# First layer: eight modulation units ahead of the in-projection, three steps from the table of places, 32-row extra rounds

## The chip, the cores and the metric

One core of a Trainium2 chip runs the whole program in one launch. The metric is device time in microseconds. TensorE (PE) does matrix products, PEld is its weight load, VectorE (DVE) elementwise work, ScalarE (ACT) activations and copies, GpSimd (POOL) a few operations and the indirect transfers; SyncE (SP) issues most transfers. Each engine keeps its own program order, and they meet at semaphores.

## What is computed

Two layers over 256 latent and 256 context tokens of width 1024. Each layer has a mixing half and a mixture of experts, both behind a modulated norm. Cut to what matters:

```python
for l in range(2):
    sh1, sc1, gt1, sh2, sc2, gt2 = split(silu(c) @ w_mod[l] + b_mod[l], 6)   # same for c_ctx
    hx = rms_norm(x, g_norm1[l]) * (1 + sc1) + sh1                           # hc from ctx
    zx = hx @ w_in[l]                      # q, k, v | Hyena 3x256 | Conformer 2x256 | 3x1024 gates
    x = x + gt1 * branch_merge(zx, attention, lp)      # Hyena filter: sin FFN, decay, FFT
    hx2 = rms_norm(x, g_norm2[l]) * (1 + sc2) + sh2
    x = x + gt2 * moe(hx2)                 # 16 experts, 2 per token: (silu(t@g) * (t@u)) @ d
```

The context tokens take the same path in layer 0; in layer 1 only their keys and values are needed.

## The kernel before

**Units.** Weights of the mixing half come in units of 1 MB. `UnitOrder` lists them: "mod" j (256 columns of the 24 blocks of w_mod), "in" j (256 columns of w_in, two output tiles), the gates, the projections and "out". Layer 0 has `UnitOrder(16, 1, 0)`: sixteen mod units first, then each of the eight in-units followed by one mod unit. `issue` is the order in which SyncE loads them and `buffer` where each lands: `stage` 0 to 2 in turn, the units 3 to 8 of layer 0 in six spare megabytes. A load waits until the unit that held the buffer before is used: a mod unit by TensorE (`zr`), any other by its split.

**Splits.** Every unit but mod is split for precision: ScalarE writes `whi` from the staged unit, VectorE the remainder `wlo`. `ahead` says at which unit a split is done; at an in-unit it is that of the next one, at the last unit before the gates it is that of gate_5. Three products (h_hi with whi, h_lo with whi, h_hi with wlo) make one term.

**A mod unit** is eight small products into a bank, a copy to `modrow` by ScalarE, and two 2-column products a unit later that add to the columns in bank 7 (`modcol`). At unit 23 the columns of 23 are made at once.

**The normed input.** For each of eight tiles VectorE writes `hn`, ScalarE `hm` in two halves and `h_hi`, VectorE `h_lo`. Layer 0 makes one tile at each of the mod units 8 to 15 (`H_SLOT`). The Hyena filter of layer 0 is made between the first units: two sines with their arguments at units 1 to 4, the taps at 4, the total at 6.

**Experts.** After routing, tokens are scattered by expert rank into `x_rows` in memory. The plan fixes the steps (27 in layer 0, 18 in layer 1), each of 64 or 32 rows of one expert. For a step TensorE makes the transposed columns (`step_columns`), gate and up (`gate_up`), a turn and `down`; VectorE copies `xg`, `gu_sb` and makes `act_a`; ScalarE does silu, `yrow` and its output transfers. The columns come from rows loaded back (`xpick`, eight transposes), except for the first `PICKED[l]` steps: those come from the resident rows `trow` by a product with a 0/1 table `pick` that VectorE builds from the places. TensorE's order is gate_up(s), columns(s+1), down(s-1), turn(s). Weights have two slots of six 1 MB pieces; the first expert's fourth piece, and all behind it on SyncE, waits for the first rows to be loaded back (`xload0`). What overflows the plan is done in rounds of `C` = 64 rows, counted on the chip, at least one per layer.

In layer 0 ScalarE issues, at step 1, the loads of the next layer's filter, which land on `trow`, so it first waits until the picked columns are made (`xT_mm` at `PICKED`). The 42 transfers that zero `x_rows` and `y_rows` go out in pairs, one pair with each unit's load from in_1 on.

Of the kernel before, what the change touches and what calls it, by code (L numbers as in the profile page):

```python
# [8 lines left out]
C = 64  # L9
PICKED = (1, 3)  # L10
# [6 lines left out]
class ExpertPlan:  # L17


    def __init__(self, caps, order, tokens, experts):  # L20
# [3 lines left out]
        self.extra = 2 * tokens // C + 1  # L24
# [124 lines left out]
def hybrid_backbone(nc, A, out):  # L149
# [17 lines left out]
    ROWS = -(-max(p.extra_base + (p.extra + 1) * C for p in plans) // P) * P  # L167
# [23 lines left out]
    class UnitOrder:  # L191
# [4 lines left out]
        def __init__(self, mods_first, mods_each, lead):  # L196
# [20 lines left out]
            if lead == 0:  # L217
                self.ahead[self.at["in", 0] - 2].append(0)
# [6 lines left out]
            self.issue = list(range(self.count))  # L225
            self.buffer = [n % RING for n in range(self.count)]
            if lead == 0:

                self.buffer[RING:3 * RING] = [4 + i for i in range(2 * RING)]
            if lead:  # L230

                self.issue = [self.at["in", 0], self.at["in", 1]]
                for j in range(8):
                    self.issue += [self.at["mod", j0 + mods_each * j + i] for i in range(mods_each)]
                    if j < 6:
                        self.issue.append(self.at["in", j + 2])
                self.issue += range(self.first_gate, self.count)
                for n, (kind, j) in enumerate(units):
                    if kind == "in":
                        self.buffer[n] = j % 2  # L240
                    elif kind == "mod":
                        self.buffer[n] = 2 + j % 2
                    else:
                        self.buffer[n] = (n - self.first_gate) % RING
# [16 lines left out]
    orders = [UnitOrder(16, 1, 0)] + [UnitOrder(LEAD, 2, LEAD) for l in range(1, DEPTH)]  # L261
# [27 lines left out]
    with ctx:  # L289
# [127 lines left out]
        extra_f = at_byte("extra_f", [P, NO], f32, R9 + 6 * K + 768)  # L417
        rank_i = at_byte("rank_i", [1, NE], i32, R9 + 6 * K + 864)
        extra_i = at_byte("extra_i", [1, NO], i32, R9 + 6 * K + 928)
# [91 lines left out]
        def _(sp):  # L511
# [3 lines left out]
            for l in range(DEPTH):  # L515
# [22 lines left out]
                for i, n in enumerate(order.issue):  # L538
# [9 lines left out]
                    if l == 0 and at["in", 1] <= n < at["in", 1] + ROWS // P:  # L548
                        b = n - at["in", 1]
                        load("all", "rows_zeroed", x_rows[b * P:(b + 1) * P, :], A["c_zero"])  # L550
                        load("all", "rows_zeroed", y_rows[b * P:(b + 1) * P, :], A["c_zero"])
# [114 lines left out]
        def _(act):  # L666
# [8 lines left out]
            for l in range(DEPTH):  # L675
# [8 lines left out]
                H_SLOT = at["mod", 8] if l == 0 else -KT - 1  # L684
# [96 lines left out]
                for n, (kind, j) in enumerate(units):  # L781
                    m = first_tile[n]
                    if l > 0 and n == at["in", 0]:
                        for i in range(KT, 2 * KT):
                            input_half(i)
                    for p in ahead[n]:
# [9 lines left out]
                    if l == 0 and n in (2, 4):  # L796
                        sine(n // 2 - 1)
# [169 lines left out]
                places = [(row, w) for z, use, fill, row, w in plan.steps] + [(plan.extra_base, C)]  # L967
# [64 lines left out]
                with act.Fori(0, count) as i:  # L1032
                    s = i + STEPS
                    act.wait_ge(S("xT_mm"), s + 1)
                    act.dma_start(xpick[:, LAST % XR, :], x_rows[bass.ds(i * C + plan.extra_base + C, C), :]).then_inc(S(f"xload{LAST % XR}"), 16)
                    act.wait_ge(S("act_a"), s)
                    silu(s, C)
                    act.wait_ge(S("used15"), i + plan.uses[1] + 1)
                    act.wait_ge(S("y_out"), s * 64)
                    y_out(s, bass.ds(i * C + plan.extra_base, C), C)  # L1040
# [41 lines left out]
        def _(dve):  # L1082
# [15 lines left out]
            for l in range(DEPTH):  # L1098
# [8 lines left out]
                H_SLOT = at["mod", 8] if l == 0 else -KT - 1  # L1107
# [127 lines left out]
                for n, (kind, j) in enumerate(units):  # L1235
# [9 lines left out]
                    if n == H_SLOT:  # L1245
                        modulation(0, 8, l)
                        dve.sem_inc(S("mod_done"), 1)
                    if 0 <= n - H_SLOT < KT:

                        normalized(n - H_SLOT)  # L1250
# [3 lines left out]
                    if l == 0 and n in (1, 3):  # L1254
# [951 lines left out]
```

## Time and profile before

| | us |
|---|---|
| median of three runs | 1553.96 |
| lowest, highest | 1551.78, 1555.87 |
| the profiled execution | 1553.43 |
| its span, first to last instruction | 1551.6 |
| PE busy (share of the span) | 1316.7 (85%) |
| DVE, ACT busy | 606.0 (39%), 411.3 (27%) |
| mean granted clock of TensorE | 0.906 |

A share of busy time is a mean over stages. The mixing half of layer 0 ends near 510 us, its expert steps run from 558 to 876 and the extra round to 895; layer 1 follows. A timeline row gives start and length in us, engine, line, operation, output and inputs, count, and in brackets the idle time before it and what ended it. A granted clock of 1.00 is 2.4 GHz, 0.50 is 1.2 GHz. Products in f32 are recorded twice each, so 32 of them are 64 records.

### The profile page before, as it was taken

The numbers are of one execution on the slowest core, as the hardware profiler recorded it, in microseconds if no ns is written. First come the engines' busy times: TensorE is split into PE (matmuls) and PEld (weight loads), VectorE is DVE, ScalarE is ACT, GpSimd is POOL, SyncE is SP. The second block draws the span as 40 slices with busy tenths as digits, with TensorE's granted clock in tenths as the row PEclk, the third lists the DMA queues.
The fourth block names the chain that finished last, engine by engine and source line by source line (L and its number), as shares of the span: only waits on it lengthen the run. The fifth ranks groups of instructions, "written<-read, shape, count | busy, mean of one in ns | idle before, by whom it ended". The sixth has DMA issues, their size and how long they took to land.

```text
span 1551.6 us, 19850 instructions
## 1 busy us (share of the span) xinstructions
PE 1316.7 (85%) x8062; PEld 823.7 (53%) x8062; DVE 606.0 (39%) x1068; ACT 411.3 (27%) x643; POOL 116.8 (8%) x111
## 2 busy tenths in 40 slices
PE   3889999899999898999989837988799569777883
PEld 1477777787776453333333336877698335222331
DVE  0445567685461611121121154658766421010112
ACT  1432236452341401001000035336545300000000
POOL 0000000000040010000000020029502010000000
PEclk9889999999999779899999977989999758778897
DMA  9675754212211599779997935862333099999894
GB/s 384 243 282 227 301 234 174 82 55 82 109 56 52 218 343 387 274 297 369 369 382 277 366 135 204 322 238 106 129 143 111 0 381 403 400 404 398 350 415 168
DMA packets 64079, 382.83 MB, mean 247 GB/s; under 512 B 9552, under 2 KB 14228, under 8 KB 24532
## 3 DMA queue, kind: packets, MB, share of 16 engines
q1 hardware_dynamic: 45120, 339.76, 55.9%
q10 hardware_dynamic: 14772, 24.88, 4.9%
q0 software_dynamic: 4096, 16.91, 3.0%
q8 instruction: 64, 1.05, 0.3%
q14 instruction: 27, 0.22, 0.0%
HBM read 360.15 MB, written 43.38 MB: 260 GB/s over the span
## 4 chain that ended last, share of the span: by engine, by line
issue 43%; PE 36%; DVE 9%; ACT 4%; DMA 4%; POOL 3%; ACTq 0%; POOLq 0%; DVEq 0%; SPq 0%
PE bank L1719 9%; PE bank L1720 8%; PE bank L1721 8%; PE bank L1727 2%; POOL m_lo L636 2%; PE bank L1685 1%; DMA hrow_d<-in_hy_bias 1%; ACT L670 1%; DMA stage<-in_in 1%; DVE wlo L1087 1%; PE bank L1984 1%; POOL x_rows L650 1%; DMA yg<-y_rows,rowid 1%; PE bank L1896 1%; DVE conv L1093 1%
## 5 line engine op out<-in xcount | busy, mean ns | idle before, releaser
L2070 PE MATMUL bank<-wexp,xg 128*64 128x512 f32 (+1 forms) x1504 | 300.9, 658 | 66.2 <-DMA wexp<-in_expert 63.1
L1719 PE MATMUL bank<-h_hi,whi 128*128 128x512 f32 (+1 forms) x640 | 227.6, 356 | 6.6 <-DVE h_lo L1087 5.5
L1720 PE MATMUL bank<-h_lo,whi 128*128 128x512 f32 (+1 forms) x640 | 221.0, 345 | 0.0
L1721 PE MATMUL bank<-h_hi,wlo 128*128 128x512 f32 (+1 forms) x640 | 220.6, 345 | 0.0
L2070 PEld LDWEIGHTS bank<-wexp,xg 128*64 128x64 f32 (+1 forms) x1504 | 80.3, 132 | 247.2 <-issue 159.2
L1087 DVE TENSOR_TENSOR wlo<-stage,whi 128x2048 fp32r<-128x2048 f32 x56 | 132.3, 2370 | 65.5 <-ACT whi L670 64.3
L2085 PE MATMUL bank<-wexp,act_a 128*32 128x256 f32 (+1 forms) x1056 | 148.3, 502 | 6.2 <-DVE act_a L1087 6.2
L670 ACT ACTIVATE yrow<-bank 128x512 f32<-128x512 f32 (+1 forms) x47 | 24.0, 511 | 446.1 <-PE bank L2085 379.0
L1719 PEld LDWEIGHTS bank<-h_hi,whi 128*128 128x128 f32 x640 | 125.0, 195 | 28.0 <-DVE h_lo L1087 7.5
L1600 DVE COPY gu_sb<-bank 128x512 f32<-128x512 f32 x47 | 32.5, 692 | 262.6 <-PE bank L2070 262.6
L1720 PEld LDWEIGHTS bank<-h_lo,whi 128*128 128x128 f32 x640 | 125.5, 196 | 13.4 <-issue 0.5
L1721 PEld LDWEIGHTS bank<-h_hi,wlo 128*128 128x128 f32 x640 | 125.1, 196 | 13.7
L670 ACT ACTIVATE whi<-stage 128x2048 fp32r<-128x2048 f32 x56 | 107.0, 1912 | 87.8 <-DMA stage<-in_in 44.7
L1087 DVE TENSOR_TENSOR act_a<-act_s,bank 128x256 f32<-128x256 f32 (+1 forms) x47 | 17.3, 367 | 230.2 <-ACT act_s L670 230.2
L2085 PEld LDWEIGHTS bank<-wexp,act_a 128*32 128x32 f32 (+1 forms) x1056 | 49.6, 127 | 74.9 <-issue 55.0
L658 POOL DMA_INDIRECT yg<-y_rows,rowid x12 | 13.4, 1116 | 626.1 <-DVEq L1644 623.1
L670 ACT ACT_TABLE_LOAD x45 | 57.7, 1283 | 7.2 <-issue 6.4
L1093 DVE SCALAR_TENSOR_TENSOR conv<-glu,vec,conv 128x512 f32<-128x512 f32 (+1 forms) x90 | 57.5, 686 | 0.9
L670 ACT ACTIVATE act_s<-bank 128x256 f32<-128x256 f32 (+1 forms) x47 | 16.0, 340 | 151.7 <-issue 89.7
L1727 PE MATMUL bank<-stage,cst 128*32 128x256 f32 x416 | 33.2, 444 | 25.4 <-DMA vec<-in_vec 14.5
L1719 PE MATMUL bank<-m_hi,whi 128*128 128x512 f32 (+1 forms) x128 | 45.2, 353 | 4.2 <-POOL m_lo L636 4.1
L1685 PEld LDWEIGHTS bank<-tables,xpick 64*128 64x128 f32 (+1 forms) x344 | 26.4, 147 | 38.2 <-issue 38.2
(281 smaller groups left out, 1706.3 us busy)
## 6 DMA issues: line engine op xcount, KB each, us to landing
wexp<-in_expert SPq DMA_DIRECT2D x192, 1024.0 KB, 15.6
stage<-in_in SPq DMA_DIRECT2D x40, 1024.0 KB, 4.9
stage<-in_mod SPq DMA_DIRECT2D x26, 1024.0 KB, 7.3
spare<-in_mod SPq DMA_DIRECT2D x14, 1024.0 KB, 18.2
x_rows<-in_c_zero SPq DMA_DIRECT2D x21, 512.0 KB, 7.4
y_rows<-in_c_zero SPq DMA_DIRECT2D x21, 512.0 KB, 9.0
stage<-in_out SPq DMA_DIRECT2D x8, 1024.0 KB, 4.9
raw<-in_mod SPq DMA_DIRECT2D x8, 1024.0 KB, 6.9
```

The source lines that it names most:

```text
L636: nc.gpsimd.tensor_tensor(m_lo[:, t, 0:T], merged[:, t, 0:T], m_hi[:, t, 0:T].bitcast(f32), SUB).then_inc(S("m_lo"), 1)
L670: return nc.scalar.activation(out_, in_, f, **kw)
L1087: return V.tensor_tensor(o, x, y, op)
L1093: return V.scalar_tensor_tensor(out=o, in0=x, scalar=s, in1=y, op0=op0, op1=op1)
L1600: V.tensor_copy(gu_sb[:, :], bank[0][:, :]).then_inc(S("gu_sb"), 1)
L1685: return nc.tensor.transpose(o, i, ident[0:n, 0:n])
L1719: MM(o, w[0], x_[0], start=start, stop=False)
L1720: MM(o, w[0], x_[1], start=False, stop=False)
L1721: return MM(o, w[1], x_[0], start=False, stop=stop)
L1727: ins = MM(o[g:g + 32, 0:UW], cst[:, k, :], w[:, k, :], start=(k < 4), stop=(k >= 4))
L2070: ins = MM(bank[0][g * w:(g + 1) * w, :], x_[:, 2 * j + k, :], wexp[:, z, j, c], start=(first_ == 0), stop=(last_ == 0))
L2085: ins = MM(bank[3][h * w:(h + 1) * w, 0:8 * w], a_[:, kk, :], wexp[:, z, 4 + j, c], start=(kk == 0), stop=(kk == 3))
```

## The change

Four things in layer 0, and one in both layers. The order becomes `UnitOrder(8, 2, 0)`: eight mod units first, then two after each in-unit; in-units all land in stage 0, mod 0 to 5 in the spare megabytes, later mod units in stage 1 and 2 in turn, gates again in 0 to 2 in turn. The eight tiles of the normed input are made in one go at in_0; the filter's pieces and the zero transfers move to other units. The wait for `xload0` ahead of the first expert's fourth piece is gone. `PICKED` of layer 0 is 3. In both layers the extra rounds have `E` = 32 rows.

```diff
-PICKED = (1, 3)
+PICKED = (3, 3)
...
-        self.extra = 2 * tokens // C + 1
+        self.extra = 2 * tokens // HALF_STEP + 1
...
-                self.ahead[self.at["in", 0] - 2].append(0)
+                self.ahead[6].append(0)
...
+            else:
+                self.issue = list(range(j0)) + ins(0) + pair(0) + ins(1)
+                for j in range(1, 8):
+                    self.issue += ins(j + 1) + pair(j)
+            self.issue += range(self.first_gate, self.count)
+            self.buffer = []
+            for n, (kind, j) in enumerate(units):
+                if kind == "in":
+                    self.buffer.append(j % 2 if lead else 0)
+                elif kind == "mod" and lead:
+                    self.buffer.append(2 + j % 2)
+                elif kind == "mod":
+
+                    self.buffer.append(4 + j if j < 2 * RING else 1 + j % 2)
+                else:
+                    self.buffer.append((n - self.first_gate) % RING)
...
-    orders = [UnitOrder(16, 1, 0)] + [UnitOrder(LEAD, 2, LEAD) for l in range(1, DEPTH)]
+    orders = [UnitOrder(8, 2, 0)] + [UnitOrder(LEAD, 2, LEAD) for l in range(1, DEPTH)]
...
-                            sp.wait_ge(S("xload0"), 16)
...
+                    if l == 0 and n == at["in", 0]:
+                        for k in range(KT):
+                            input_tile(k)
...
-                    if 0 <= n - H_SLOT < KT:
-
-                        input_tile(n - H_SLOT)
...
-                    if l == 0 and n == at["mod", 16]:
+                    if l == 0 and n == at["mod", 11]:
                         dve.wait_ge(S("f_mm"), 5)
...
-                    if l == 0 and n == 6:
+                    if l == 0 and n == at["mod", 9]:
                         pe.wait_ge(S("f_abs"), 2)
                         filter_total(habs)
...
-                    columns(LAST % XR, C)
-                    gate_up(s, 1, i + plan.loaded[1] + 1, C)
+                    columns(LAST % XR, E)
+                    gate_up(s, 1, i + plan.loaded[1] + 1, E)
```

What stands on ScalarE at the end of the in-projection, from in_7's split of the gate after it to the heads' first exponentials. Before (`whi` copies are splits, stage_49 to 51 are the stages 0 to 2):

```order
L670 ACTIVATE modrow<-bank 128x256 [waits modcol,zr]
L670 ACTIVATE whi_54<-stage_51 128x2048 [waits w2_all,zr]
L670 ACT_TABLE_LOAD
L670 ACTIVATE gsig<-bank 128x512 [waits zr] x2
L670 ACTIVATE whi_52<-stage_49 128x2048 [waits w0_all,zr]
L670 ACTIVATE modrow<-bank 128x256 [waits modcol,zr]
L670 ACTIVATE oh_hi<-hyo 128x512 [waits hy_o] x2
```

Now:

```order
L672 ACTIVATE modrow<-bank 128x256 [waits modcol,zr] x2
L672 ACTIVATE whi_54<-stage_49 128x2048 [waits w0_all,zr]
L672 ACT_TABLE_LOAD
L672 ACTIVATE gsig<-bank 128x512 [waits zr] x2
L672 ACTIVATE modrow<-bank 128x256 [waits modcol,zr]
L672 ACTIVATE whi_52<-stage_50 128x2048 [waits w1_all,zr]
L672 ACTIVATE modrow<-bank 128x256 [waits modcol,zr]
L672 ACTIVATE oh_hi<-hyo 128x512 [waits hy_o] x2
```

The split of gate_5 (whi_52) now stands between the rows of unit 22 and unit 23, and reads stage 1, which unit 22 held. SyncE's load of that stage in the changed order, with the zero transfers around it:

```order
L533 DMA stage_49<-in_in 128x2048 [waits lo,hi]
L516 DMA x_rows<-in_c_zero 16x8192
L516 DMA y_rows<-in_c_zero 16x8192
L533 DMA stage_50<-in_in 128x2048 [waits zr]
L516 DMA x_rows<-in_c_zero 16x8192
```

It waits for TensorE (`zr`), where the load of the same gate before waited for a split.

ScalarE at the start of layer 0's expert steps. Before:

```order
L673 DMA decay_n<-in_c_decay 128x1024
L673 DMA fwd_n<-in_c_fwd 128x1024
L973 DMA xpick<-x_rows 64x1024 [waits xT_mm]
L670 ACTIVATE act_s<-bank 128x256 [waits aT]
L973 DMA xpick<-x_rows 32x1024 [waits xT_mm]
L670 ACTIVATE yrow<-bank 128x512 [waits used15]
```

Now, from the first of the filter's loads, whose wait for `xT_mm` is for three steps' columns instead of one (act_s is silu of step 0):

```order
L504 DMA feat<-in_c_feat 33x256 [waits xT_mm]
L504 DMA fw_84<-in_hy_w 33x64
L504 DMA fw_85<-in_hy_w 64x64
L504 DMA fw_87<-in_hy_w 64x512
L504 DMA hrow_n<-in_hy_bias 1x256
L675 DMA decay_n<-in_c_decay 128x1024
L675 DMA fwd_n<-in_c_fwd 128x1024
L672 ACTIVATE act_s<-bank 128x256 [waits aT]
L672 ACTIVATE yrow<-bank 128x512 [waits used15]
```

The row loads have moved behind, and silu of step 0 stands right behind the seven loads.

## Rows read from the trace of the kernel before

**Rows 1.** The page, its first line.

```profile
span 1551.6 us, 19850 instructions
```

**Rows 2.** Timeline of PE, 25 to 100 us: start, length, engine, line, operation.

```profile
45.62 1.98 PE L1744 MATMUL bank<-fw,fh 64*128 64x512 f32 x4 [0.27 <-ACT fh L670]
...
56.65 1.94 PE L1727 MATMUL bank<-spare,cst 128*32 128x256 f32 x16
...
83.28 0.80 PE L1719 MATMUL bank<-h_hi,whi 128*128 128x512 f32 x1 [1.04 <-DVE wlo L1087]
...
97.27 0.50 PE L1735 MATMUL bank<-tables,modrow 128*128 128x2 f32 x4
97.70 1.07 PE L1727 MATMUL bank<-stage,cst 128*32 128x256 f32 x16
```

**Rows 3.** Timeline of DVE, 25 to 100 us.

```profile
42.32 0.53 DVE L1090 TENSOR_SCALAR fh<-bank,vec 64x256 f32<-64x256 f32 x1 [11.40 <-PE bank L1741]
...
47.54 3.35 DVE L1156 RECIPROCAL rs<-rs 128x512 f32<-128x512 f32 x1 [2.23 <-ACT rs L670]
...
59.73 0.19 DVE L1087 TENSOR_TENSOR modT<-bank,vec 128x32 f32<-128x32 f32 x1 [7.51 <-PE bank L1735]
...
63.00 0.69 DVE L1087 TENSOR_TENSOR h_lo<-hm,h_hi 128x512 fp32r<-128x512 f32 x1 [1.22 <-ACT h_hi L670]
```

**Rows 4.** Timeline of ACT and its issues, 25 to 100 and 555 to 600.

```profile
61.21 1.09 ACT L670 ACTIVATE hm<-hn,modT,amp 128x256 f32<-128x256 f32 x2
...
78.99 1.91 ACT L670 ACTIVATE whi<-stage 128x2048 fp32r<-128x2048 f32 x1 [4.91 <-DMA stage<-in_in]
...
559.47 0.37 ACTq L501 DMA_DIRECT2D feat<-in_c_feat  x1
...
562.31 0.45 ACTq L673 DMA_DIRECT2D fwd_n<-in_c_fwd  x1
```

**Rows 5.** Busy time by stretch: PE, PEld, DVE, ACT, POOL (count), PEclk, DMA share, GB/s.

```profile
544.00:557.00 13.00, 13.00 (x63) 13.00 (x62) 1.99 (x11) 0.00 (x0) 6.75 (x7) 0.50 0.94 380
...
1261.00:1263.00 2.00, 2.00 (x20) 2.00 (x20) 0.59 (x1) 0.00 (x0) 0.00 (x0) 1.00 1.05 438
1264.00:1269.00 5.00, 4.86 (x22) 3.01 (x22) 0.42 (x1) 0.02 (x1) 0.00 (x0) 0.50 1.02 428
```

**Rows 6.** Timeline of PE, 174 to 223 us: its two waits there.

```profile
179.59 1.06 PE L1685 MATMUL bank<-tables,zhy 128*128 128x128 f32 x8 [2.80 <-DVE zhy L1087]
...
219.86 0.61 PE L1735 MATMUL bank<-tables,modrow 128*128 128x2 f32 x4 [0.50 <-ACT modrow L670]
```

**Rows 7.** The page, transfers: count, size of one, median us to landing.

```profile
stage<-in_in SPq DMA_DIRECT2D x40, 1024.0 KB, 4.9
```

**Rows 8.** Timeline of PE, 540 to 640 us, layer 0's first expert steps.

```profile
543.42 13.88 PE L2054 MATMUL bank<-pick,trow 128*128 128x64 f32 x64 [0.50 <-DVE pick L1087]
558.16 8.18 PE L2070 MATMUL bank<-wexp,xg 128*64 128x512 f32 x24 [0.85 <-DVE xg L1597]
567.36 1.94 PE L2070 MATMUL bank<-wexp,xg 128*64 128x512 f32 x8 [1.03 <-DMA wexp<-in_expert]
...
570.73 7.09 PE L2070 MATMUL bank<-wexp,xg 128*64 128x512 f32 x32
...
626.70 1.93 PE L2070 MATMUL bank<-wexp,xg 128*32 128x512 f32 x8 [2.23 <-DMA wexp<-in_expert]
...
629.61 4.88 PE L2085 MATMUL bank<-wexp,act_a 128*64 128x512 f32 x16
```

**Rows 9.** Waits of PE, 558 to 872 and 614 to 629: total us, times, longest.

```profile
PE bank L2070 <- DMA wexp<-in_expert: 16.5, 11, 3.2
...
PE bank L2070 <- DMA wexp<-in_expert: 7.3, 4, 2.9
```

**Rows 10.** Timeline of PE, 840 to 895 us: a 32-row step, the extra round.

```profile
843.46 3.64 PE L2070 MATMUL bank<-wexp,xg 128*32 128x512 f32 x32
...
877.75 8.83 PE L2070 MATMUL bank<-wexp,xg 128*64 128x512 f32 x32 [0.87 <-DVE xg L1597]
...
889.04 3.65 PE L2085 MATMUL bank<-wexp,act_a 128*64 128x512 f32 x16 [0.99 <-DVE act_a L1087]
```

More of the change, by code:

```diff
@@ L166, in hybrid_backbone @@
     NO = max(p.extra for p in plans)
-    ROWS = -(-max(p.extra_base + (p.extra + 1) * C for p in plans) // P) * P
+    E = HALF_STEP
+    ROWS = -(-max(p.extra_base + (p.extra + 1) * E for p in plans) // P) * P
     TWO_PI_HI, TWO_PI_LO, ROUND = 6.28125, 2 * math.pi - 6.28125, 1.5 * 2.0 ** 23
@@ L223, in __init__ @@
                 self.ahead[n].append(self.part[n] + 2)
[L225 to L229, printed above, removed]
+            ins = lambda j: [self.at["in", j]] if j < 8 else []
+            pair = lambda j: [self.at["mod", j0 + mods_each * j + i] for i in range(mods_each)]
             if lead:
-                self.issue = [self.at["in", 0], self.at["in", 1]]
+                self.issue = ins(0) + ins(1)
                 for j in range(8):
[L234 to L244, printed above, removed]
+                    self.issue += pair(j) + ins(j + 2)
+            else:
[13 more added lines that the diff above has]
+                    self.buffer.append((n - self.first_gate) % RING)
             assert sorted(self.issue) == list(range(self.count))
@@ L795, in _ @@
                         fn(modrow[:, j % 2, :], z(m)[:, 0:UW], ACT.Copy).then_inc(S(f"zf{m % 2}"), 1)
-                    if l == 0 and n in (2, 4):
-                        sine(n // 2 - 1)
+                    if l == 0 and n in (2, 5):
+                        sine(n // 4)
                     if l == 0 and n in (0, 1):
@@ L966, in _ @@
                 LAST = STEPS - PICKED[l]
-                places = [(row, w) for z, use, fill, row, w in plan.steps] + [(plan.extra_base, C)]
+                places = [(row, w) for z, use, fill, row, w in plan.steps] + [(plan.extra_base, E)]
                 def load_rows(s):
@@ L1244, in _ @@
                         low_half(2 * KT - 1)
-                    if n == H_SLOT:
+                    if l == 0 and n == at["in", 0]:
                         modulation(0, 8, l)
                         dve.sem_inc(S("mod_done"), 1)
-                    if 0 <= n - H_SLOT < KT:
-                        normalized(n - H_SLOT)
+                        for k in range(KT):
+                            normalized(k)
+                            if k >= 1:
+                                low_part(k - 1)
+                        low_part(KT - 1)
                     if kind not in ("proj_h", "proj_a", "proj_c"):
@@ L1253, in _ @@
                             split(p)
[L1254 to L1256 removed]
+                    if l == 0 and n in (1, 5):
+                        sine_argument(n // 4, n // 4 + 1, l, 3, habs[0:64, 0, 0:SEQ])
+                    if l == 0 and n == at["in", 0]:
                         dve.wait_ge(S("tab_in"), 32)
@@ L1266, in _ @@
                         inverse_rms("n1", TOK, bank[2])
-                    if l == 0 and n == at["mod", 19]:
+                    if l == 0 and n == at["mod", 15]:
                         dve.wait_ge(S("f_mm"), 6)
@@ L1536, in _ @@
                 v.then(tt(over, counts, cap, SUB))
-                v.then(ts(chunks, over, C / 2 - 0.5, 1.0 / C, ADD, MUL))
+                v.then(ts(chunks, over, E / 2 - 0.5, 1.0 / E, ADD, MUL))
                 v.then(ts(chunks, chunks, ROUND, None, ADD))
@@ L1546, in _ @@
                 v.then(tt(starts, end, chunks, SUB))
-                v.then(ts(move, starts, float(C), float(plan.extra_base), MUL, ADD))
+                v.then(ts(move, starts, float(E), float(plan.extra_base), MUL, ADD))
                 v.then(tt(move, move, cap, SUB))
@@ L1637, in _ @@
                 with dve.Fori(0, count) as i:
-                    columns(i + STEPS, C)
+                    columns(i + STEPS, E)
                     dve.wait_ge(S("used13"), i + plan.uses[1] + 1)
                     pairs()
-                    product(i + STEPS, C)
+                    product(i + STEPS, E)
                 dve.wait_ge(S("y_out"), (count + STEPS) * 64)
@@ L2151, in _ @@
                     pe.sem_inc(sem("all", "passed"), 1)
-                    columns(LAST % XR, C)
-                    gate_up(s, 1, i + plan.loaded[1] + 1, C)
+                    columns(LAST % XR, E)
+                    gate_up(s, 1, i + plan.loaded[1] + 1, E)
                     pe.wait_ge(S("act_a"), s)
-                    turn(s, C)
-                    down(s, 1, i + plan.loaded[1] + 1, C)
+                    turn(s, E)
+                    down(s, 1, i + plan.loaded[1] + 1, E)
                 def next_sums(t):
```

27 lines of the change are left out of this document (10 added, 17 removed).

## The prediction

> **What bounds the kernel now.** I read the page, then TensorE's rows in order of time, then those of the engine that ends each gap. The profiled execution took 1553.43 us (median of the three shown 1553.96), of which 1551.6 us are the span [rows 1]; the sum is made against 1553.43. Three stretches matter. Up to 83.28 us the first modulation units run, and the in-projection starts only there [rows 2]. From then to the expert steps TensorE is nearly never idle: the waits that concern us are 2.80 us for zhy and 0.50 us for modrow [rows 6]. In layer 0's expert steps, 314 us, it waits for weights for 16.5 us in all, 7.3 of them at step 5 [rows 9]. So outside the start an added TensorE instruction costs its full length, and what only brings transfers forward gains at most those 16.5 us.
>
> **The start.** Modulation unit 7 ends much as before. It now stands behind the two filter taps, whose second sine stands behind the mean square's root and reciprocal (3.35 us, ending near 50.5) and six argument operations of some 2.4 us in all (the first 0.53) [rows 3]: sine near 53, taps 1.98, unit 7 at the low clock 1.94 [rows 2], the last columns some 2. That puts the modulation of the norm at 58.7 where it was 59.73, and the first h_lo, 3.96 us after it [rows 3], ends at 62.7. The split of in_0 is done by then, as its load goes out with the first nine. So the in-projection starts at 62.7 instead of 83.28: 20.6 us earlier. But all eight h tiles are now made while in_0 runs. ScalarE needs 1.09 us for a tile's two halves [rows 4] and some 0.6 for its high part, 1.67 us a tile, more than the three matmuls that wait for it (0.43 us each at the low clock), so the first half of in_0 ends at 62.7 + 7 x 1.67 + 1.3 = 75.7; the second takes 5.5 us at full clock, 10.3 at half, and I take 8.3. In_0 ends at 84.0 against 97.27 [rows 2]: **-13.3 us** (-16 to -11).
>
> The eight units moved into the in-projection cost there 0.43 for columns (97.27 to 97.70) and 1.0 for the product, 1.43 us each [rows 2], with nothing that hides it: **+11.4**. The filter's total, moved from the start, adds 1.9, by the taps (four records of the same 512 columns, 1.98), and the 2-column products after in_1, which start with the clock nearer its fall, about 0.7: **+2.6**. The wait for zhy of 2.80 us gets 1.4 us more cover: **-1.4**.
>
> **The wait that takes its place.** The buffer of gate_5 is now that of modulation unit 22, so SyncE may issue its load only when TensorE has finished unit 22; before, it was in_7's, free a unit earlier. On ScalarE the split of gate_5 stands between modrow 22 and modrow 23, and TensorE wants modrow 23 at once for its last columns. Landing takes 4.9 us [rows 7], the copy into whi 1.91 [rows 4], modrow some 0.4: TensorE, with unit 23 and a pair of columns (1.4) still to do, idles some 6.1 us where it idled 0.50 [rows 6], and the clock then falls. How long it stays low shows at 558.16: 24 records took 8.18 us, where full clock gives 7.09 for 32 [rows 8], so some 5 to 6 us ran at half. That loses about 3 us in the scores and gate_4. **+8.5** (5 to 10). VectorE's own delay (the split, then hyo, then the head's maxima) ends just before TensorE asks for probs; it is next in line. Together the first part is -13.3 + 11.4 + 2.6 - 1.4 + 8.5 = **+7.8 us** (+1 to +12). The zero copies, one pair fewer and starting later, stay hidden: the heaviest in-unit moves 6.3 MB in some 14.4 us, near the queue's peak, but its loads have a unit's slack.
>
> **Rows from the table.** Steps 1 and 2 make their columns by 64 matmul records each instead of eight transposes, 0.7 us. The one such step shown took 13.88 us [rows 8] at a granted clock of 0.50, 1.2 GHz, all through [rows 5]; at 2.4 GHz it would be 6.9. Which of the two? Layer 1's picks began at full clock after dense products; it was 1.00 in 1261 to 1263 and 0.50 from 1264, though TensorE was busy throughout and what it did was almost all weight loads [rows 5]. I take 3 us at full clock and the rest at half: 11.0 us a step, +20.6 for both (12.5 to 26.5). The products behind them then start at the low clock, some 2.4 us more after the first.
> The Trainium skill, "TensorE: Matmul & The Clock Gate", Part 1, "What's actually happening", has the clock throttled by default and released by how busy the array has been; these rows have it fall under a TensorE that never paused. By that rule read as busy time the added steps keep full clock, which is the first rival below.
>
> ScalarE now waits at step 1 for the columns of step 2 (the wait is for as many steps as come from the table) before it issues the seven loads of the next filter, and silu of step 0 stands behind them. Before, that wait was long fulfilled. TensorE, after its columns for step 2, needs that silu for down of step 0: seven issues from 559.47 to 562.76, 3.3 us [rows 4], silu and product 1.0: **+4.3**, and down runs at the low clock, +2.4.
> What it gives back: the weights of steps 0 and 2 no longer late, -1.4; the 7.3 us at step 5 [rows 9], since those weights were queued behind the held ones, while now the transfers are earlier and TensorE later; and the low clock that this wait brought, in the step (eight records 1.93 where full clock gives half, three of four times, some 3.2 in all) and after it (down 4.88 instead of 3.65 [rows 8, 10], and the like, 1.6). Sum: 20.6 + 2.4 + 4.3 + 2.4 + 0.3 for a turn - 1.4 - 7.3 - 3.2 - 1.6 = **+16.5 us** (+5 to +22). The other waits for weights, some 8 us at later steps, belong to slots that come free just before, and stay.
>
> **The extra round** handles 32 rows instead of 64. Each layer had one round; by the reference's routing the smallest expert has 5 and 3 tokens, so it stays one. A 32-row gate/up step takes 3.64 us, a 64-row one 7.09 at full clock; layer 0's round took 8.83, partly at the low clock, and down 3.65 [rows 8, 10]. Layer 0: gate/up -3.2, down -1.7, copies -0.8, turn +0.45, two more output issues +1.6: -3.7. In layer 1 the round's own last weights land near 1520, which leaves about -2.3. **-6.0** (-8 to -3). The table of rounds doubles, +0.5 us of VectorE behind the picks, hidden.
>
> **Sum**: 7.8 + 16.5 - 6.0 = +18.3, hence 1553.4 + 18.3 = **1571.7 us**.
>
> **Rivals.**
> 1. The clock stays up in the picks, as they follow dense products. Columns cost 7.0 each, nothing behind them slows: the second part is +5.5, total +7.3, **1561 us**. For it: the steps before are dense; against it: the rows at 1264.
> 2. The new wait on gate_5 does not bite, for the load lands in unit 23's and the scores' shadow: -8.5, **1563 us**. For: transfers are few there; against: the load cannot leave before unit 22 is done, and ScalarE keeps program order.
> 3. Faster: the stream of expert weights sets the end of layer 0's steps. Then steps 1 and 2 replace waits, and the stream, no longer held from about 545 to 566, ends 20 us earlier: 7.8 - 20 - 6.0 = -18.2, **1535 us**. It decides only where waits for weights exceed what the picks add; they are 16.5 of 314 us [rows 9], against 25 added, and most come after the picks.
> 4. Worse: everything bites twice, each pick at the low clock (13.9), the late split also delays VectorE into the heads, and a late filter load stops step 3: +28 to +38, **about 1586 us**.
>
> **How the numbers follow.** My forecast (1564 to 1580) 0.57; rival 1 0.13; rival 2 0.09; rival 3 0.07; rival 4 0.08; near nothing, when rivals 1 and 2 hold together (-1.2 us, 1552), 0.06. The range from 1558 to 1584 takes in rivals 1 and 2 and leaves out 3, half of 4 and the near nothing. A measurement here tells about 0.3%, 4.7 us, from no change. Faster 0.07, same 0.07, slower 0.86.
>
> **What the profile after would show.** In-projection from about 63 us, with TensorE waiting for h_lo seven times; in_0 over near 84. A wait of some 6 us for modrow just ahead of the first scores. Two further rows of pick products, 9 to 12 us each, the clock at 0.50 in their second half; a wait of some 4 us for act_a right behind the second, ScalarE's seven issues in it; no wait for weights at step 5. The extra round's gate/up at 3.6 to 5.6 us. I am wrong if the picks run at 1.00, if the modrow wait is under 2 us, or if later weight waits vanish with the hold.

## The result and the profile after

| | before | after |
|---|---|---|
| median of nine runs each, us | 1555.34 | 1562.65 |
| lowest, highest | 1551.78, 1557.55 | 1558.94, 1567.97 |
| the profiled execution | 1553.43 | 1562.65 |
| its span | 1551.6 | 1560.8 |

The ratio is 1.0054, 95% interval 1.0042 to 1.0067: slower by 8.4 us (6.5 to 10.4); the medians alone differ by 7.3. Ratios leave out disturbed executions, of which there was one, of 3164 us, in experiment 11. The forecast was 1571.7 with a range of 1558 to 1584. The time lies in the range, but 10 us below the sum of +18.3, below the likeliest case's own 1564, and next to what rival 1 gave (1561). The span grew by 9.2 us; where it did is read from TensorE's rows, against [rows 2, 6, 8, 10].

The page of the profile after, its first line:

```profile
span 1560.8 us, 20173 instructions
```

Timeline of PE in the kernel after, 50 to 100 and 216 to 236 us, with two rows of ACT ahead of the second wait:

```profile
53.65 3.78 PE L1743 MATMUL bank<-fw,fh 64*128 64x512 f32 x4 [4.53 <-ACT fh L672]
...
65.23 0.77 PE L1718 MATMUL bank<-h_hi,whi 128*128 128x512 f32 x1 [4.14 <-DVE h_lo L1088]
...
71.73 0.50 PE L1718 MATMUL bank<-h_hi,whi 128*128 128x512 f32 x1 [0.61 <-DVE h_lo L1088]
...
83.03 1.93 PE L1726 MATMUL bank<-stage,cst 128*32 128x256 f32 x32
```

```profile
218.22 1.91 ACT L672 ACTIVATE whi<-stage 128x2048 fp32r<-128x2048 f32 x1 [4.82 <-DMA stage<-in_in]
220.03 0.36 ACT L672 ACTIVATE modrow<-bank 128x256 f32<-128x256 f32 x1
```

```profile
220.45 1.01 PE L1734 MATMUL bank<-tables,modrow 128*128 128x2 f32 x4 [6.11 <-ACT modrow L672]
```

The in-projection starts at 65.23 instead of 83.28, and in_0 is over at 83.03 instead of 97.27: 14.2 us earlier. By 214.3, ahead of the wait for modrow, 5.0 of that is left (before: 219.4), so the eight units and the filter's total added 9.2. The wait is 6.11 us instead of 0.50, and since gate_5's split had to land and be copied first (218.22, 1.91 long), nothing but ScalarE's order makes it. With the low clock behind it the first head's transposes start at 236.66 instead of 232.91: +3.75. The picked product of step 0 begins at 545.30 instead of 543.42: +1.9.

Timeline of PE in the kernel after, 540 to 640 us, layer 0's first expert steps:

```profile
545.30 13.89 PE L2053 MATMUL bank<-pick,trow 128*128 128x64 f32 x64 [3.19 <-DVE pick L1088]
560.04 9.63 PE L2069 MATMUL bank<-wexp,xg 128*64 128x512 f32 x32 [0.85 <-DVE xg L1597]
569.60 7.36 PE L2053 MATMUL bank<-pick,trow 128*128 128x64 f32 x64
576.79 0.61 PE L1685 MATMUL bank<-tables,gu_sb 128*128 128x128 f32 x4
577.74 7.09 PE L2069 MATMUL bank<-wexp,xg 128*64 128x512 f32 x32 [0.34 <-DVE xg L1597]
584.76 7.36 PE L2053 MATMUL bank<-pick,trow 128*128 128x64 f32 x64
597.00 6.49 PE L2084 MATMUL bank<-wexp,act_a 128*64 128x512 f32 x16 [4.88 <-DVE act_a L1088]
```

Busy time of the three picked products (columns as in rows 5), and the waits of PE from 558 to 880 (total, times, longest):

```profile
545.50:559.00 13.50, 13.50 (x64) 13.49 (x64) 5.79 (x19) 0.00 (x0) 7.24 (x8) 0.50 1.01 405
569.60:576.80 7.20, 7.20 (x67) 7.20 (x65) 0.69 (x1) 0.00 (x0) 0.00 (x0) 1.00 1.02 426
584.80:592.00 7.20, 7.20 (x66) 7.18 (x64) 0.00 (x0) 0.00 (x0) 0.00 (x0) 1.00 1.00 285
```

```profile
PE bank L2069 <- DMA wexp<-in_expert: 7.6, 5, 3.8
PE bank L2084 <- DVE act_a L1088: 4.9, 1, 4.9
```

The two added products took 7.36 us each at a granted clock of 1.00, not 11.0 with the clock falling. Step 0's product, made of the same instructions, ran at 0.50 from end to end, with TensorE busy for 13.50 of 13.50 us. The wait for act_a stands behind the second (4.88 us), and the first down runs partly at the low clock (6.49 us instead of 3.65). Waits for weights are 7.6 us in all where they were 16.5 [rows 9]: the 7.3 of step 5 are gone, the later ones stay. Against the kernel before, TensorE is 19.6 us later between the first gate/up and that of step 2 (560.04 to 604.00, before 558.16 to 582.56), gets back 0.6 at step 2 and 12.2 at and behind step 5, and 0.4 later: +6.4 over all 27 steps.

The end of layer 0's extra round in the kernel after: PE, then ACT and POOL, which the next layer waits for.

```profile
882.96 3.43 PE L2084 MATMUL bank<-wexp,act_a 128*32 128x256 f32 x32 [4.01 <-DVE act_a L1088]
...
887.60 3.64 PE L2069 MATMUL bank<-wexp,xg 128*32 128x512 f32 x32 [0.60 <-DVE xg L1597]
...
893.93 1.93 PE L2084 MATMUL bank<-wexp,act_a 128*32 128x256 f32 x32 [0.76 <-DVE act_a L1088]
918.96 3.67 PE L1685 MATMUL bank<-tables,comb 128*128 128x128 f32 x16 [23.09 <-DVE comb L1094]
```

```profile
889.18 1.74 ACTq L988 DMA_DIRECT2D y_rows<-yrow  x4
...
897.49 0.38 ACT L672 ACTIVATE yrow<-bank 128x256 f32<-128x256 f32 x1 [3.94 <-DMA y_rows<-yrow]
898.05 2.92 ACTq L988 DMA_DIRECT2D y_rows<-yrow  x4
```

```profile
903.58 2.96 POOL L660 DMA_INDIRECT yg<-y_rows,rowid  x1 [348.71 <-DVEq L1644]
```

Gate/up and down are as short as a 32-row step's [rows 10], and TensorE's last down ends 5.1 us earlier against the turn of step 26. But `yrow` has one buffer: ScalarE copies the round's output only when the last step's has landed (3.94 us idle for that transfer), then issues four transfers in 2.92 us. The gather starts at 903.58, and TensorE waits 23.09 us for comb, where it waited 19.14. Of 5.1 us, 1.2 arrive in this profile. The buffer is only a part of that: the copy starts 1.63 us behind the last down, before 0.13. In five of the ten kernels of this study with 32-row rounds it starts 0.15 or 0.16 us behind, and the gather still starts 6.1 to 6.8 us behind the down, against 4.7 in all four kernels with 64 rows. What makes the rest is open; the round's output leaves in four transfers instead of two.

### The profile page after: what moved, and what is told of

Read it like the earlier page. It is cut to its first block, busy times and chain, and to the rows that moved or that the text cites. A ratio compares the mean times of both kernels' runs of the same rounds, so it can differ in the third digit from the quotient of the medians.

```text
span 1560.8 us, 20173 instructions
## 1 busy us (share of the span) xinstructions
PE 1315.5 (84%) x8214; PEld 834.7 (53%) x8214; DVE 608.7 (39%) x1076; ACT 413.1 (26%) x645; POOL 118.1 (8%) x111
## 4 chain that ended last, share of the span: by engine, by line
issue 43%; PE 36%; DVE 9%; ACT 5%; DMA 3%; POOL 3%; ACTq 0%; POOLq 0%; DVEq 0%; SPq 0%
PE bank L1718 8%; PE bank L1720 8%; PE bank L1719 8%; PE bank L1726 2%; POOL m_lo L638 2%; PE bank L1685 2%; DMA hrow_d<-in_hy_bias 1%; ACT hm L672 1%; ACT L672 1%; DVE conv L1094 1%; DMA stage<-in_in 1%; DVE wlo L1088 1%; PE bank L1734 1%; POOL x_rows L652 1%; DMA yg<-y_rows,rowid 1%
## 5 line engine op out<-in xcount | busy, mean ns | idle before, releaser
L2069 PE MATMUL bank<-wexp,xg 128*64 128x512 f32 (+1 forms) x1504 | 287.8, 643 | 58.9 <-DMA wexp<-in_expert 56.0
L1718 PEld LDWEIGHTS bank<-h_hi,whi 128*128 128x128 f32 x640 | 124.1, 194 | 35.9 <-DVE h_lo L1088 13.9
L660 POOL DMA_INDIRECT yg<-y_rows,rowid x12 | 14.3, 1196 | 627.6 <-DVEq L1644 624.5
L2053 PE MATMUL bank<-pick,trow 128*128 128x64 f32 (+1 forms) x288 | 46.5, 338 | 13.0 <-DVE pick L1088 13.0
L2053 PEld LDWEIGHTS bank<-pick,trow 128*128 128x128 f32 x288 | 45.6, 254 | 17.3 <-issue 17.3
## 6 DMA issues: line engine op xcount, KB each, us to landing
spare<-in_mod SPq DMA_DIRECT2D x14, 1024.0 KB, 12.6
```

Source lines behind the costliest of these rows:

```text
L1718: MM(o, w[0], x_[0], start=start, stop=False)
L2053: ins = MM(bank[1][:, k * w:(k + 1) * w], trow[:, t, k * P:(k + 1) * P], pick[:, s, t * w:(t + 1) * w], start=(t == 0), stop=(t == NT - 1))
L2069: ins = MM(bank[0][g * w:(g + 1) * w, :], x_[:, 2 * j + k, :], wexp[:, z, j, c], start=(first_ == 0), stop=(last_ == 0))
```

## Experiments

Each ratio is to the kernel before, on the same chip; 0.001 is 1.6 us. The kernel after stands at 1.0054. A difference between two of these kernels is taken from their ratios and is uncertain by 3 to 5 us, as the intervals show.

**1. The order of units alone** (the other three edits of the change undone)

```diff
-PICKED = (3, 3)
+PICKED = (1, 3)
...
-        self.extra = 2 * tokens // HALF_STEP + 1
+        self.extra = 2 * tokens // C + 1
...
-    E = HALF_STEP
+    E = C
...
+                            sp.wait_ge(S("xload0"), 16)
```

> The changed kernel with only its order of units kept: one step from the table, the wait for the first rows ahead of the fourth expert piece restored, 64-row extra rounds. Theory A, the forecast's own term for the first part: +7.8 us over the kernel before (+1 to +12). Theory B, read off the two traces: +3.75 us at the first head's transposes and +1.9 us when the routing begins, so +1.9 to +3.8 in all, with a wait of about 6.1 us for modrow ahead of the first scores. If the routing's chain on VectorE starts as in the changed kernel, the first picked product begins 1.9 us later than before.

Measured: 1.0020 (1.0008 to 1.0032), +3.1 us (1.2 to 5.0). The first part is worth 3 us, not 7.8. The wait for modrow is there, 6.04 us, and the picked product begins at 545.08, 1.7 us later than before.

**2. ScalarE's order ahead of the first scores**

```diff
+                    late = l == 0 and n == at["mod", 23]
                     for p in ahead[n]:
-                        split(p)
+                        if not late:
+                            split(p)
...
                         fn(modrow[:, j % 2, :], z(m)[:, 0:UW], ACT.Copy).then_inc(S(f"zf{m % 2}"), 1)
+                    if late:
+                        split(ahead[n][0])
```

> The changed kernel with one thing moved: ScalarE copies modrow of unit 23 first and splits gate_5 behind it. Theory A (the order on ScalarE alone makes the 6.1 us wait and the low clock behind it): the wait falls below 1 us, the scores start 5.5 us earlier at full clock, and the kernel is 8 to 9 us faster than the changed one, that is within 1 us of the kernel before. Theory B (what the forecast named as next in line): VectorE still has to wait for gate_5's split before it makes the heads' maxima, so TensorE waits for probs 3 to 6 us instead, and the gain is 2 to 5 us.

Measured: 1.0051 (1.0031 to 1.0071), no gain. The wait for modrow is gone, and TensorE stands as long a little later. Timeline of PE in this kernel, 228 to 236 us:

```profile
228.03 0.39 PE L1724 MATMUL bank<-h_hi,wlo 128*128 128x512 f32 x1
234.38 1.97 PE L1689 MATMUL bank<-tables,probs 128*128 128x128 f32 x8 [5.97 <-DVE probs L1095]
```

VectorE must make gate_5's remainder before it comes to the head's maxima. This is what the prediction called next in line; it is there in full.

**3. VectorE's order as well** (the split moves behind the copies of hyo on ScalarE, behind the maxima on VectorE, and the two conv taps that VectorE did at unit 22 are left to later units)

```diff
                             fn(oh_hi[:, t, 0:T], hyo[:, t, 0:T], ACT.Copy).then_inc(S("oh_hi"), 1)
+                    if late:
+                        split(ahead[n][0])
...
-                    if kind not in ("proj_h", "proj_a", "proj_c"):
+                    if kind not in ("proj_h", "proj_a", "proj_c") and not late:
...
                         stt(two(small[:, 4:4 + NT]), two(small[:, 0:NT]), -1.0, own, MUL, MUL).then_inc(S("nmax"), 1)
+                        if late:
+                            split(ahead[n][0])
...
-                    if at["in", 7] <= n < at["gate", 8] and n + 1 != at["proj_h", 0] and taps_done < 31:
+                    if at["in", 7] <= n < at["gate", 8] and n + 1 != at["proj_h", 0] and taps_done < 31 and not (l == 0 and n == at["mod", 22]):
```

> As g1_gate, and on VectorE too: gate_5's remainder stands behind the first head's maxima instead of ahead of them, and the two conv taps that VectorE does at unit 22 are left to later units; on ScalarE the split stands behind the copies of hyo. In g1_gate the 6.1 us wait for modrow had turned into one of 5.97 us for probs. Theory A (these two instruction groups on VectorE are what is late): the wait for probs falls to 0 to 1.5 us, and the kernel is 6 to 9 us faster than the changed one, near 1555. Theory B (the head's own chain of maxima, exponentials and scaling, 7.5 us, plus the outputs of hyo are too long for 11 us of gate_4): 3 us or more remain and the gain is 3 us or less.

Measured: 1.0012 (0.9994 to 1.0030), 6.5 us less than the kernel after (3.1 to 9.9). The same place in its timeline:

```profile
227.71 1.03 PE L1692 MATMUL bank<-tables,probs 128*128 128x128 f32 x8
...
233.14 1.19 PE L1966 MATMUL bank<-pT,vr 128*64 128x128 f32 x16 [2.32 <-DVE pT L1395]
```

The probs are in time, 8.95 us earlier than after's 236.66; 2.32 us come back at pT, behind the remainder that now stands there. Experiments 2 and 3 together show one late transfer reaching TensorE by two engines, of which only the first is seen in the profile. How much of the gain is the taps' and how much the split's was not separated.

**4. The filter loads behind silu of step 0**

```diff
-                    if aside and s == 1:
-                        act.wait_ge(S("xT_mm"), PICKED[l])
-                        filter_loads(act, l + 1)
...
                         silu(s - 1, places[s - 1][1])
+                    if aside and s == 1:
+                        act.wait_ge(S("xT_mm"), PICKED[l])
+                        filter_loads(act, l + 1)
...
```

> The changed kernel with ScalarE's wait for three steps' columns and its seven filter loads moved from ahead of silu of step 0 to just behind it. Theory A: the 4.88 us wait for act_a ahead of the first down and its low clock (6.49 instead of 3.65 us) both go, 7.7 us less in all. Theory B: the time given back at step 5 (10.6 us between the traces) was there only because TensorE came later; then 3 to 6 us of waits for weights come back at step 5 and the gain is 2 to 5 us.

Measured: 1.0009 (0.9998 to 1.0020), 7.0 us less than after (4.4 to 9.6). Timeline of PE in this kernel, 587 to 600 us:

```profile
587.68 7.36 PE L2053 MATMUL bank<-pick,trow 128*128 128x64 f32 x64
594.97 3.65 PE L2084 MATMUL bank<-wexp,act_a 128*64 128x512 f32 x16
```

No wait for act_a, down at full clock, and nothing returns at step 5. Theory A holds, and its 7.7 us lies within the interval.

**5. One step from the table, no hold**

```diff
-PICKED = (3, 3)
+PICKED = (1, 3)
```

> The changed kernel with one step from the table instead of three, still without the hold on the expert weights. Two products of 7.20 and 7.36 us become eight transposes of 0.71 us each, and the 7.7 us around the first down go: 20.8 us off TensorE's path. Theory A (the removed hold alone ends the waits for weights at step 5): all of it shows, 1542 us. Theory B (the waits vanished because TensorE came 21 us later): some 10 us of waits for weights are back at steps 2 to 5 and the kernel stands near 1552. Theory C, the forecast's: products of 11 us each at a falling clock, which would give some 28 us before waits; the traces already show 7.2.

Measured: 1.0039 (1.0022 to 1.0056), 2.3 us less than after, which the intervals do not tell from nothing. Neither A nor B as written: from the first gate/up to that of step 2 TensorE gains 4.0 of the 20.8 us (39.97 us instead of 43.96). The other 16.8 are eaten by a wait that nobody had listed and the low clock behind it. Timeline of PE, 560 to 592 us:

```profile
562.92 9.91 PE L2069 MATMUL bank<-wexp,xg 128*64 128x512 f32 x32 [0.85 <-DVE xg L1597]
587.56 1.11 PE L1685 MATMUL bank<-tables,xpick 64*128 64x64 f32 x8 [14.73 <-DMA xpick<-x_rows]
```

The issues of the row loads (count, duration, first and last start), 540 to 600 us, in this kernel, in the kernel after, and in experiment 6 below:

```profile
L974 ACTq DMA_DIRECT2D xpick<-x_rows x5: 472/562/616, 584.1 to 589.8; - x5
```

```profile
L974 ACTq DMA_DIRECT2D xpick<-x_rows x3: 326/499/599, 581.3 to 582.2; - x3
```

```profile
L975 ACTq DMA_DIRECT2D xpick<-x_rows x3: 326/499/599, 563.5 to 564.4; - x3
```

They wait for the scatter. Its transfers in the same three kernels:

```profile
L652 POOL DMA_INDIRECT x_rows<-trow,rowid x8: 957/962/1014, 547.6 to 556.5; - x8
```

```profile
L652 POOL DMA_INDIRECT x_rows<-trow,rowid x8: 957/961/1234, 544.7 to 553.9; - x8
```

```profile
L653 POOL DMA_INDIRECT x_rows<-trow,rowid x8: 961/963/1230, 548.5 to 557.7; - x8
```

The last of them was issued at 556.5, 553.9 and 557.7. With the hold the row loads go out 5.8 us behind it, without it 27.6 (one step from the table) and 27.4 (three). So the hold keeps the weight stream off the scatter, and three steps from the table are what lets the kernel do without it: the two edits are one. The prediction priced them apart.

**6. The hold back, three steps from the table**

```diff
+                            sp.wait_ge(S("xload0"), 16)
```

> The changed kernel with the wait for the first loaded rows restored ahead of the first expert's fourth weight piece; three steps still come from the table. Theory A (TensorE, some 20 us later at step 5, gives the weights their time; the hold matters little): no wait for weights at step 5, about 1 us at step 0, 1 to 3 us slower than the changed kernel. Theory B, the forecast's split of the cause (the weights of step 5 are late because those ahead of them were held): the 7.3 us of waits and the 3.3 us of low clock at step 5 come back, 8 to 11 us slower.

Measured: 1.0058 (1.0032 to 1.0084), not to be told from after, and no wait for weights at step 5 (6.6 us in all from 558 to 885). That TensorE comes about 20 us later is enough to end that wait; the removed hold is not needed for it. Theory B falls. Whether removing the hold would be enough by itself is not shown, as in experiment 5 TensorE came to step 5 late too.

**7. The picked products twice** (steps 1 and 2 of layer 0 make their columns twice over; the rest is the kernel after)

```diff
-                        for k in range(KT):
+                        for k in 2 * list(range(KT)) if l == 0 and s > 0 else range(KT):
```

> The changed kernel with the products from the table made twice at steps 1 and 2 (same result, 128 records a step instead of 64); nothing else differs. Theory A (the clock stays up in such products if it was up when they began): 7.0 us more a step, 14 us in all, near 1577, granted clock 1.00 through both. Theory B, the forecast's (the clock falls some 3 us into a row of products that are almost all weight loads; the changed kernel only escaped it because its rows were short): 20 to 28 us more, 1583 to 1590, with the clock at 0.50 in part of them.

Measured: 1.0146 (1.0121 to 1.0171), 14.3 us above after (10.0 to 18.7), as theory A has it (14); B's 20 to 28 are out. Busy time by stretch in this kernel, one in each doubled product:

```profile
574.00:588.00 14.00, 14.00 (x127) 13.99 (x126) 0.69 (x1) 0.00 (x0) 0.00 (x0) 1.00 0.84 334
596.00:610.00 14.00, 14.00 (x125) 13.69 (x123) 0.00 (x0) 0.00 (x0) 0.00 (x0) 1.00 0.52 216
```

Fourteen microseconds of almost nothing but weight loads, twice, at 1.00 throughout. So products of this form, 64 columns to each weight load, keep full clock once they have it, and the forecast's reading of [rows 5] was wrong for them. It does not show that a row of weight loads never lowers the clock. Busy time by stretch in the kernel before, under 32 products of 2 columns each (111.27, 5.17 long):

```profile
112.00:113.00 1.00, 1.00 (x11) 1.00 (x11) 0.00 (x0) 0.00 (x0) 0.00 (x0) 1.00 0.71 115
113.00:114.00 1.00, 1.00 (x8) 1.00 (x8) 0.00 (x0) 0.00 (x0) 0.00 (x0) 0.65 0.79 311
114.00:115.00 1.00, 1.00 (x6) 1.00 (x7) 0.00 (x0) 0.00 (x0) 0.00 (x0) 0.50 0.96 401
```

The clock fell there with TensorE busy throughout. The rows of [rows 5] from 1261 us on are of products with 32 columns. No run varied the width alone.

**8. 64-row extra rounds, on two bases**

```diff
-        self.extra = 2 * tokens // HALF_STEP + 1
+        self.extra = 2 * tokens // C + 1
...
-    E = HALF_STEP
+    E = C
```

> The changed kernel with the extra rounds of both layers back at 64 rows. Theory A, the forecast's term: the short round saves 6.0 us (3.7 and 2.3), so this kernel is 6 us slower than the changed one, near 1568. Theory B, from the traces: TensorE's last down of layer 0 ends 5.1 us earlier against the stretch before it, but comb then waits 23.09 us instead of 19.14, since yrow has one buffer and each output must land before the next copy, so only 1.2 us in layer 0 and 1.3 us in layer 1 arrive; this kernel is then 2 to 3 us slower than the changed one, near 1565, with a wait for comb of about 19 us.

> As g3_s1, with the extra rounds at 64 rows, beside it on the same chip. Theory A (the 32-row round saves what x1_64's times say, 8 us): 8 us slower than g3_s1. Theory B (what x1_64's trace says: comb's wait grows as the round shrinks): 2 to 3 us slower.

Measured: on the kernel after 1.0106 (1.0080 to 1.0133), 8.1 us slower than with 32 rows; on the best kernel (9) 1.0004 (0.9991 to 1.0016) against 0.9966, 5.9 us (2.8 to 9.0). The forecast's 6.0 fits both; my theory B of 2 to 3 us, read from one pair of profiles, is at the lower edge of the second interval and below the first (3.5 to 12.6), so probably too small. The wait for comb does grow as it said: in the second pair, from 860 to 935 us, 64 rows first, then 32:

```profile
PE bank L1692 <- DVE comb L1098: 19.3, 1, 19.3
```

```profile
PE bank L1692 <- DVE comb L1098: 22.2, 1, 22.2
```

From the first picked product of a layer to comb, the 32-row kernel of that pair is 2.5 us shorter in layer 0 (366.2 against 368.7) and 1.9 in layer 1. Those 4.4 us are shown; the rest of the 5.9 is not located.

**9. Both repairs: the diffs of experiments 3 and 4 in one kernel**

> The changed kernel with both repairs at once: gate_5's split moved as in g3_gate, and the filter loads behind silu of step 0 as in s1_silu. If the two waits are independent, their gains add: -6.5 and -7.0 us against the changed kernel's +8.4, so -5 us against the kernel before, near 1549 (ratio 0.997). Rival: with both gone, TensorE comes 14 us earlier at the expert steps and 5 us or more returns there as waits for weights; then it stands level with the kernel before.

Measured: 0.9966 (0.9950 to 0.9982), **1551.78 us** beside 1555.47: by the ratio 5.3 us faster than the kernel before (2.8 to 7.8; the medians differ by 3.7) and 13.7 faster than the kernel after. The two gains add (6.5 + 7.0 = 13.5). No further wait comes back at the expert steps: those for weights are 7.6 us in all, as in the kernel after.

**10. Two steps from the table, on top of 9**

```diff
-PICKED = (3, 3)
+PICKED = (2, 3)
```

> As g3_s1, with two steps from the table instead of three. One product of 7.36 us becomes eight transposes of 0.71: -6.6 us. Against it: without the hold the rows to be loaded back are issued only 27 us after the last scatter (5 us with the hold) and land near 587 us, about when step 2's columns would be due. Theory A: they land in time, 6 us faster than g3_s1. Theory B: TensorE waits 3 to 8 us for xpick at step 2, and nothing is gained.

Measured: 0.9984 (0.9970 to 0.9998), no better than 9. Theory B; timeline of PE, 574 to 590 us:

```profile
585.57 0.81 PE L1692 MATMUL bank<-tables,xpick 64*128 64x64 f32 x8 [4.03 <-DMA xpick<-x_rows]
```

**11. The expert side of the kernel before, with 32-row rounds and the diff of experiment 3**

```diff
-PICKED = (3, 3)
+PICKED = (1, 3)
...
+                            sp.wait_ge(S("xload0"), 16)
```

> The changed kernel with the expert side of the kernel before (one step from the table, the hold on the weights), but with 32-row rounds and gate_5's split moved as in g3_gate. The parts as measured add to 3.1 (u1_units) - 6.5 (g3_gate) - 2 to 8 (x1_64) = -5 to -11 us against the kernel before, 1543 to 1549. If steps from the table and the missing hold had been worth something by themselves, it would be slower than g3_s1; by the traces they cost 14.6 us of products and give 10.6 us at step 5, so it should be 2 to 5 us faster than g3_s1.

Measured: 0.9982 (0.9966 to 0.9998), 2.5 us slower than 9 where 2 to 5 faster was expected; the intervals overlap. Waits of PE for weights at step 5, 610 to 628 us:

```profile
PE bank L2077 <- DMA wexp<-in_expert: 7.2, 4, 2.8
```

With one step from the table and the hold they are back in full. Once silu is out of the way, three steps from the table cost about what the waits did, no more.

## Why the prediction was off by ten

**Step "Rows from the table": mis-sized, and by its mechanism.** The forecast took 11.0 us a step, 3 at full clock and the rest at half, from the fall at 1264 [rows 5]. Both took 7.36, and experiment 7 shows 14 us at 1.00. So +20.6 was 13.0 (start to start, 7.19 and 7.36, less what the transposes and the turn took), and the +2.4 for products behind them at the low clock was nothing. That is 10 us, as much as the whole miss; the other errors below, with a part that stays open, cancel against each other. The forecast had named this sign itself: "I am wrong if the picks run at 1.00". Rival 1 had it right, at 0.13, and gave 1561. That the time still fell in the range is owed to rival 1 being taken in, not to the forecast's mechanism.

What I had called proof were rows of another product, with 32 columns to a weight load instead of 64, in a stretch where TensorE had just stood 9.84 us for the first pick of layer 1 and was at 0.50 until about 1260; the picks end at 1265.05, so of the 5 us from 1264 only 3.01 are weight loads. Its 32 records took 3.76 us in 11 of the 14 profiles of this study and 4.44 to 4.49 in three, of which the kernel before was one: one profile was no ground for a rule. The Trainium skill, "TensorE: Matmul & The Clock Gate", Part 1, "What's actually happening", ties the clock to how busy the array has been. If that is read as the busy time of these rows, experiment 7 agrees (busy for 14.00 of 14 us at 1.00), but two places do not, and there the measurement decides: step 0's product stays at 0.50 while TensorE is busy for 13.50 of 13.50 us, and takes 13.88 or 13.89 us in all 14 profiles; and the 2-column products at 113 us see the clock fall under a TensorE that never paused. What tells these cases apart is open.

**The same step's wait**, +4.3 for act_a and +2.4 for down: 4.88 and 2.8, and experiment 4 takes both away. Right. **What it gives back**, 12.1 us at and behind step 5: 12.2, right in size; of the two causes named (weights no longer queued behind held ones, TensorE later) experiment 6 shows the second alone to be enough. That the hold protects the scatter was not seen; it cost nothing here, only because nobody asks for rows before 611 us.

**The start**, -13.3: -14.2. The sine came 0.65 us later than estimated and the taps ran at the low clock (3.78 instead of 1.98), which put the first h_lo 2.5 us late; the tiles then came at 1.65 us each as worked out, and the second half ran at full clock. Errors of both signs.

**The in-projection**, +12.6 (units 11.4, filter and products 2.6, zhy -1.4): 9.2. The eight units cost 10.3, the filter's total 1.4, and zhy's wait was 1.40 instead of 2.80, as forecast. The 2-column products after in_1 took 3.74 us, where they had taken 5.17, not 0.7 more: in both kernels the clock falls from 1.00 to 0.50 under them, in the kernel before in their middle (113 to 114 us), in the kernel after near their end (104 to 105).

**The wait that takes its place**, 6.1 us and 3 of low clock, +8.5: 6.11 and +8.75 to the first head. Right, rival 2 falls. VectorE was indeed next in line, by less than experiment 2 needed to win anything. The first part as a whole, +7.8, measured +3.1 (1.2 to 5.0); besides the in-projection, 1.9 us went between the first head and the routing, where the rows differ only in how long the clock stayed low behind equal waits.

**The extra round**, -6.0: 5.9 (2.8 to 9.0). Right in size; that part of its gain would be lost between the last down and the gather was not said.

**The sum.** Put with what was measured, +3.1 + 6.4 - 5.9 is +3.6, and the kernel measured +8.4. In the profiles the missing part stands between comb of layer 0 and the first pick of layer 1, where no edit acts: 334.9 us before, 339.1 after. Over the 14 profiles this stretch takes 334.9 to 341.3, and the kernel before's profile has the shortest. That explains some 3 us of the spans.

The second part can be taken from repeated times as well, by two pairs of kernels that differ in nothing else. The 64-row kernel of experiment 8 (1.0106) against experiment 1 (1.0020) gives 13.4 us (8.9 to 17.9); experiment 3 (1.0012) against experiment 11 (0.9982) gives 4.7 (0.9 to 8.4). They lie on both sides of the 6.4 that the rows give, and the first takes in even the forecast's 16.5. So what is shown of this part is the cost of its picks, 13.0 us instead of 20.6, by the rows; its size as a whole is known only to lie between some 5 and 13 us, and with that the sum and the 8.4 are within the noise of each other.

Rivals 3 and 4 did not come: waits for weights fell by 8.9 us, not by more than the picks added.

## What to carry over

A late transfer that two engines must both copy reaches TensorE twice: move only the first engine's work and the wait moves with it; look at both orders before pricing either. A wait that holds back a large stream may protect a small transfer elsewhere, so ask what lands during the hold before it is taken away. When work ahead of a chain of transfers gets shorter, look at what the chain waits for next, the landing of its outputs and the one buffer that they leave from. And a clock seen falling in one profile is one observation: look for the same instructions elsewhere before it prices a term.

## What was not expected of the hardware

Without the hold the eight scatters land some 21 us later: the first row load goes out 27.4 us after the last scatter was issued (after) instead of 6.0 (before), and the hold brings it back to 5.8 (experiment 6). That they land late is read from the row loads, which wait for them. From 550 to 580 us the queues move 424 GB/s in the kernel after, 322 before and 352 with the hold put back: with the large transfers running, small ones that another engine has issued take longer.

A TensorE that is busy all the time can stay at 0.50 (step 0's product, 13.9 us, in all 14 profiles) and can fall from 1.00 (the 2-column products at 113 us before), and the same kind of work, 64-column products, holds 1.00 for 14 us once it has it.

Equal waits are followed by low clock of different lengths. In layer 1 TensorE waits 2.87 us (after) and 2.86 (before) for merged, with the same instructions behind. The 8 us from there, after, then before (busy times and clock as in rows 5):

```profile
1101.00:1109.00 8.00, 7.22 (x38) 7.22 (x39) 3.25 (x9) 0.37 (x1) 7.27 (x9) 0.57 0.00 0
```

```profile
1094.00:1102.00 8.00, 6.62 (x48) 5.61 (x48) 5.52 (x10) 0.60 (x1) 7.37 (x8) 1.00 0.00 0
```

One kept 1.00, the other had a mean of 0.57. One such place is worth 2.6 us (36 products in 7.25 us instead of 4.68), as much as several terms of the sum; one profile against another can't settle terms of that size, repeated times can.
